# A reworked opening and one weighted sum for two norms, in a two-block transformer kernel on one core

## The chip, the core and the metric

The kernel runs on one core of a Trainium2 chip. The metric is the device time of one execution in microseconds (us); a version's time is the median of its runs. The matrix engine is called PE here, the vector engine DVE, the scalar engine ACT; SP is the engine that issues most loads, POOL the fourth compute engine.

## What is computed

Two transformer blocks follow each other on 256 tokens of width 1024. The parts that matter here:

```python
def rmsnorm(x, g):
    y = x * lax.rsqrt(jnp.mean(x * x, axis=-1, keepdims=True) + EPS)
    return y * g
# opening of the first block: modulation by a condition vector, then the norm and the projections
sh1, sc1, ... = jnp.split(silu(c) @ w_mod + b_mod, 6)          # the same for the context with c_ctx
hc = rmsnorm(xc, n1) * (1 + csc1) + csh1                       # 256 context tokens
h  = rmsnorm(x,  n1) * (1 + sc1)  + sh1                        # 256 tokens
q, k, v, ... = split(h @ w_in);  kc, vc = split(hc @ w_in[:, KV])
...                                                            # attention, convolution, PEER experts
# between the two blocks
x = rmsnorm(x, final_g)                                        # end of the first block
h = concatenate([meta, x])                                     # 16 meta tokens in front
n = rmsnorm(h, norm_mix)                                       # start of the second block
parts = split(n @ w_in_2)                                      # c_q, c_kv, k_pe, gq, ...
```

All data are float32. Everything is kept feature-major: 128 features on the partitions, 8 chunks `k` of them, tokens along the free dimension.

## The kernel before, in words

One program holds a hand-written instruction list for each engine; engines meet only at semaphores, and each works through its own list in order.

**Weights.** All weights come as units of 512 KB (128 x 1024) in one stream, in the order in which they are used. SP issues the loads (line 1871); a unit goes into a place of a ring as soon as what lay there is used up. In the front part, up to the first PEER, the ring has eight places (`FRONT_RING`, line 72), later four. `pe_tiles` (line 744) multiplies tile by tile: it waits until the unit has landed, until the input is ready (`t.ready`), and until the result three tiles back has been taken out of PSUM (`NPROJ`, line 58); then it issues 8 products, each two instructions of PE in float32.

**Opening.** ACT issues four loads: the small vectors, x, the context, and the common constants (`con`, with the identity matrix), then computes silu of the condition (lines 1947 to 1953). PE multiplies it with 16 `mod_row` units; each group of four units makes one row of 2 x 512 (shift and scale, for x and context). DVE takes each row out of PSUM (`take_mod_row`, line 876). `norm_x`, an object of the class `Norm` (line 779), makes the norm of x and context together: one Square over all 8 x 512 elements on ACT (line 819), 16 PE instructions with a matrix of ones that sum over features (line 836), scale and reciprocal on DVE (lines 846, 848), a root on ACT (line 823), then `apply_h1` (line 880) on DVE: all of x times the root (line 883), rows 2 and 3 taken, the wait for `mod_turned`, two small operations, and the modulation of x to `h1` in 8 pieces (line 893). ACT modulates the context's half in 8 pieces (`act_h1_context`, line 896). PE's order is: the first 8 `mod_row` tiles, the norm's sum, the other 8 tiles, then 16 small transposes of the rows (line 2057), then the group `kvq1` (lines 565 to 578): key tile over x and context (512 columns), four value tiles, four query tiles and 8 one-column modulation tiles, whose inputs ACT weighs (line 552) and DVE reduces (line 559). The first tile of `kvq1` waits for all of `h1`.

**Middle.** When the first PEER is done, DVE adds its halves into `resid` (line 1848) and counts each finished chunk in `peer_out`. After the first, ACT issues the loads of `con2`, the meta tokens and a small weight (lines 1967 to 1969). Then come two objects of `Norm`, one behind the other: `norm_final` squares `resid`, sums, inverts, roots and writes the normed x into `hin`; `norm_n2` does the same with `hin` (x and 16 meta tokens, 272 columns) and writes `n2`. DVE also copies the normed x back into `resid`. Only when all 8 chunks of `n2` are there does PE start the tiles `cq`, `ckv`, `kpe` and `gq` of the second block (line 677 on), which ACT takes.

The functions and lists that the change touches:

Of the kernel before, what the change touches and what calls it, by code (L numbers as in the profile page):

```python
# [26 lines left out]
ALU = mybir.AluOpType  # L27
# [222 lines left out]
class Tile:  # L250


    def __init__(self, unit, ready, pairs, rows, cols, engine, take):
        self.unit, self.ready, self.pairs, self.rows, self.cols = unit, ready, pairs, rows, cols
        self.engine, self.take = engine, take
        self.start, self.stop = True, True


def build(nc, stream, xT, ctxT, metaT, vectors, common, consts1, consts2, keys1, keys2, w_a2, out):
# [28 lines left out]
    scale2, _ = place("scale2", [P, KD])  # L288
    small, _ = place("small", [P, 32])
    half_gate, _ = place("half_gate", [P, KD])  # L290
    onesbuf, _ = place("onesbuf", [P, P])
    topbuf, _ = place("topbuf", [P, 2, TOPK])
    keybuf, _ = place("keybuf", [P, 2 * P])
# [268 lines left out]

    u0 = units["in_kvq"]
    weigh_here(2)
    tile("kvq1", u0[0], ("h1_ready", 2), std_pairs(u0[0], h1), P, T + CTX, "act", take_copy(k_raw))

    def v_pairs(u, src, t, n):
        return [(src[:, k, t:t + n], slot(u)[:, k * P:(k + 1) * P]) for k in range(KD)]

    for t in range(4):  # L570
        weigh_here((1, 0, 1, 0)[t])
        tile("kvq1", u0[1], ("h1_ready", 2), v_pairs(u0[1], h1, t * P, P), P, P, "act", take_copy(v_tok[:, t, :]))
    for j in range(4):
        weigh_here(1)
        tile("kvq1", u0[2 + j], ("h1_ready", 2), std_pairs(u0[2 + j], h1[:, :, 0:T]), P, T, "act",
             take_copy(q_raw[:, j, :]))
        for _ in range((0, 2, 2, 2)[j]):
            mod_tile("kvq1")
# [98 lines left out]
    group2("cq", cq_b, ("n2_ready", 1), nT, T)  # L677
    group2("ckv", ckv_b, ("n2_ready", 1), n2, TM)
    tile("kpe", units["kpe"][0], ("n2_ready", 1), std_pairs(units["kpe"][0], n2), P, TM, "act", take_copy(kpe_raw))
# [200 lines left out]
    def apply_h1(eng, root):  # L880

        rb = root.rearrange("p (o t) -> p o t", o=1).broadcast_to([P, KD, T + CTX])
        eng.tensor_tensor(xin, xin, rb, ALU.mult)
        take_mod_row(eng, 2)
        take_mod_row(eng, 3)
        eng.wait_ge(S("mod_turned"), 1)
        b = v_("b_mod", 0, 16).rearrange("p (n o) -> p n o", o=1).broadcast_to([P, 16, 2])
        chain(eng.tensor_tensor(mod[:, 0:16, :], ps[:, MOD_BANKS[0], 0:32].rearrange("p (n c) -> p n c", n=16), b, ALU.add), eng)
        g = v_("norm1", 0, 8).rearrange("p (n o) -> p n o", o=1).broadcast_to([P, 8, 2])
        chain(eng.scalar_tensor_tensor(scale1[:, :, :], mod[:, 8:16, :], 1.0, g, ALU.add, ALU.mult), eng)  # L890
        eng.drain().then_inc(S("scale1_ready"), 1)
        for k in range(KD):
            ins = eng.tensor_scalar(h1[:, k, 0:T], xin[:, k, 0:T], scale1[:, k, 0:1], mod[:, k, 0:1], ALU.mult, ALU.add)
        ins.then_inc(S("h1_ready"), 1)

    def act_h1_context(act):

        act.wait_ge(S("scale1_ready"), 1)
        for k in range(KD):
            ins = act.activation(h1[:, k, T:], xin[:, k, T:], ACT.Identity, bias=mod[:, k, 1:2], scale=scale1[:, k, 1:2])  # L900
        ins.then_inc(S("h1_ready"), 1)

    EARLY = 3

# [46 lines left out]
    def enter_act(act, b):  # L951

        for k in range(KD):
# [7 lines left out]
    norm_x = Norm(xin, sq1, KD, T + CTX, [list(range(KD))], ones, D, rs1,  # L961
                  [("x_loaded", 32), ("ones_ready", 1)], None, apply=apply_h1)
# [3 lines left out]
    norm_final = Norm(resid[:, :, :], sq2, KD, T, [list(range(KD))], ones, D, rs2, [],  # L966
                      lambda k: v_("final", k), dst=lambda k: hin[:, k, 0:T], done_each="x1_ready",
                      each=lambda k: ("peer_out", k + 1))
    norm_n2 = Norm(hin, sq2, KD, TM, [list(range(KD))], ones, D, rs2, [("meta_loaded", 16), ("norm_summed", 3)],
                   lambda k: v_("norm_mix", k), dst=lambda k: n2[:, k, :], done="n2_ready",  # L970
                   each=lambda k: ("x1_ready", k + 1))
# [892 lines left out]
    with nc.Block() as block:  # L1864
# [81 lines left out]
        def _(act):  # L1946
            act.dma_start(vec[:, :], vectors).then_inc(S("vec_loaded"), 16)
            act.dma_start(xin[:, :, 0:T], xT).then_inc(S("x_loaded"), 16)
            act.dma_start(xin[:, :, T:], ctxT).then_inc(S("x_loaded"), 16)
            act.dma_start(con[:, :], common).then_inc(S("common_loaded"), 16)  # L1950
# [19 lines left out]
            norm_final.act(act)  # L1970
            norm_n2.act(act)
# [23 lines left out]
        def _(dve):  # L1995
            dve_eng[0] = dve
            dve.wait_ge(S("vec_loaded"), 16)
            for g in range(2):
                take_mod_row(dve, g)
            norm_x.dve(dve)  # L2000
            take_tiles("dve", dve, group_of["kvq1"])
            dve.wait_ge(S("consts_loaded"), 32)
            rope_q1.dve(dve)
# [11 lines left out]
            norm_final.dve(dve)  # L2015
            dve.wait_ge(S("x1_ready"), KD)
            chain(dve.tensor_copy(resid[:, :, :], hin[:, :, 0:T]), dve)
            norm_n2.dve(dve)
            norm_cq.dve(dve)
            norm_ckv.dve(dve)  # L2020
            norm_kpe.dve(dve)
# [26 lines left out]
        @block.tensor  # L2048
        def _(pe):
            pe_tiles(pe, group_of["mod_a"][:8])  # L2050
            norm_x.pe(pe)
            pe_tiles(pe, group_of["mod_a"][8:])

            pe.wait_ge(S("mod_row_taken"), 4)
            pe.wait_ge(S("common_loaded"), 16)
            for n in range(16):
                mm = pe.transpose(ps[:, MOD_BANKS[0], 2 * n:2 * n + 2], mod_row[0:2, n * P:(n + 1) * P], ident[0:2, 0:2])
            mm.then_inc(S("mod_turned"), 1)
# [7 lines left out]
            pe_tiles(pe, group_of["out1"][-KD:])  # L2066
            norm_h2.pe(pe)
            peer_pe(pe, 1)
            pe.wait_ge(S("peer_out"), B_STAT[norm_final.g0 % 2] + 1)
            norm_final.pe(pe)  # L2070
            norm_n2.pe(pe)
            for g in ("cq", "ckv", "kpe", "gq"):
                pe_tiles(pe, group_of[g])
            norm_cq.pe(pe)
# [49 lines left out]
```

## Time and profile before

| | us |
|---|---|
| runs | 2475.23, 2468.50, 2468.41 |
| median of the runs | 2468.50 |
| the profiled execution: its own time | 2476.58 |
| the profiled execution: span from first to last instruction | 2474.70 |
| PE busy in the span | 2341.1 (95%) |
| granted PE clock, mean over the span | 0.982 of full speed |

The page covers one execution. Full speed of the PE clock is 2.4 GHz; the granted clock is given as a share of it, so 0.50 is 1.2 GHz. The view of windows gives, for a stretch of the span, the time each engine was busy; the timeline merges neighbours of one kind into one row (`x16`). The chain of waits goes back from the last instruction through whatever released each step.

### The profile page before, as it was taken

Reading aid. Unit: us, or ns where it says so; the run is one execution under the profiler, and the core shown is the slowest. Engines: PE = TensorE matmul, PEld = TensorE weight load, DVE = VectorE, ACT = ScalarE, POOL = GpSimd, SP = SyncE. Lnnn points to the kernel's source line nnn. Section 1 sums busy time; section 2 is a strip of 40 time slices with the busy share of each in tenths; the row PEclk is TensorE's granted clock in tenths of the full one; section 3 lists DMA queues with packets and bytes.
Section 4 is the critical chain, followed back from the end, with each engine's and each line's share of the span. In section 5 each row is a group of like instructions: output and inputs, shape, how many; then the busy total and the mean of one; then the engine's idle time right before and its main releaser. Section 6 shows DMA issues by size and latency. Waiting matters only on the chain.

```text
span 2474.7 us, 47019 instructions
## 1 busy us (share of the span) xinstructions
PE 2341.1 (95%) x14990; PEld 2089.3 (84%) x14990; DVE 1619.3 (65%) x3530; ACT 1219.7 (49%) x2592; POOL 423.6 (17%) x262
## 2 busy tenths in 40 slices
PE   7999999999996999999899999999999996999998
PEld 1777899999995888887777777789999996888887
DVE  2564448888759777777125674357888868777776
ACT  2455255555557555555123522045555557555554
POOL 0000000577661000000000000000366672000000
PEclk9999999999999999999999899999999999999999
DMA  7576445777771666665343323454677771566665
GB/s 273 208 227 211 162 162 170 181 184 184 181 170 19 207 209 209 210 210 178 102 145 120 111 77 99 146 173 161 182 184 178 187 180 29 183 214 213 211 213 165
DMA packets 190941, 422.64 MB, mean 171 GB/s; under 512 B 54256, under 2 KB 89328, under 8 KB 190208
## 3 DMA queue, kind: packets, MB, share of 16 engines
q1 hardware_dynamic: 149824, 413.73, 51.5%
q0 software_dynamic: 36864, 0.15, 4.8%
q10 hardware_dynamic: 4160, 7.64, 0.9%
q8 instruction: 44, 0.72, 0.1%
q14 instruction: 49, 0.40, 0.1%
HBM read 403.48 MB, written 17.96 MB: 170 GB/s over the span
## 4 chain that ended last, share of the span: by engine, by line
PE 88%; DVE 7%; issue 2%; ACT 2%; ACTq 0%; DVEq 0%; PEld 0%; PEldq 0%
PE ps L756 20%; PE ps L1411 19%; PE ps L1405 11%; PE ps L1406 11%; PE ps L1407 11%; PE ps L1412 10%; PE ps L836 2%; DVE gbuf L1656 1%; DVE arena L1690 1%; PE ps L1075 1%; PE ps L1097 1%; PE ps L1443 1%; DVE gbuf L848 0%; PE ps L1089 0%; PE ps L1681 0%
## 5 line engine op out<-in xcount | busy, mean ns | idle before, releaser
L1411 PE MATMUL ps<-csplit,hl 128*128 128x512 f32 x2048 | 719.9, 396 | 7.0 <-DVE hl L1730 7.0
L1624 POOL DMA_INDIRECT gates<-gbuf,picks_at x256 | 422.8, 1651 | 1640.2 <-DVEq L1593 1457.9
L1405 PE MATMUL ps<-hsplit,hl 128*128 128x256 f32 x2304 | 655.7, 285 | 9.6 <-DVE hsplit L945 4.6
L1406 PE MATMUL ps<-hsplit,hl 128*128 128x256 f32 x2304 | 653.9, 284 | 0.0
L1407 PE MATMUL ps<-hsplit,hl 128*128 128x256 f32 x2304 | 653.8, 284 | 0.0
L1412 PE MATMUL ps<-csplit,hl 128*128 128x256 f32 x2048 | 575.6, 281 | 0.0
L1482 ACT CAST hl<-ring 128x512 fp32r<-128x512 f32 x562 | 347.8, 621 | 356.6 <-PE ps L1407 353.1
L1485 DVE TENSOR_TENSOR hl<-ring,hl 128x512 fp32r<-128x512 f32 x562 | 389.8, 694 | 199.9 <-ACT hl L1482 189.8
L1411 PEld LDWEIGHTS ps<-csplit,hl 128*128 128x128 f32 x2048 | 385.3, 188 | 97.8 <-issue 7.3
L1405 PEld LDWEIGHTS ps<-hsplit,hl 128*128 128x128 f32 x2304 | 443.9, 193 | 11.2 <-issue 10.8
L1406 PEld LDWEIGHTS ps<-hsplit,hl 128*128 128x128 f32 x2304 | 444.5, 193 | 0.0
L1407 PEld LDWEIGHTS ps<-hsplit,hl 128*128 128x128 f32 x2304 | 444.3, 193 | 0.0
L1730 DVE TENSOR_TENSOR hl<-ring,hl 128x512 fp32r<-128x512 f32 x512 | 354.1, 692 | 75.5 <-ACT hl L1723 62.6
L1412 PEld LDWEIGHTS ps<-csplit,hl 128*128 128x128 f32 x2048 | 388.4, 190 | 0.0
L756 PE MATMUL ps<-arena,ring 128*128 128x256 f32 (+2 forms) x1496 | 348.5, 392 | 15.2 <-issue 8.3
L1723 ACT CAST hl<-ring 128x512 fp32r<-128x512 f32 x512 | 316.4, 619 | 80.5 <-PE ps L1412 80.5
L756 PEld LDWEIGHTS ps<-arena,ring 128*128 128x128 f32 x1496 | 288.0, 194 | 65.2 <-issue 24.0
L1722 ACT CAST csplit<-arena 128x256 fp32r (+1 forms) x256 | 104.2, 407 | 245.1 <-DVE arena L1700 233.4
L1727 DVE TENSOR_TENSOR csplit<-arena,csplit 128x256 fp32r<-128x256 f32 x256 | 108.9, 425 | 127.7 <-ACT csplit L1722 127.7
L1506 ACT ACTIVATE arena<-ps 128x256 f32<-128x256 f32 (+1 forms) x288 | 109.2, 379 | 10.5 <-PE ps L1407 10.5
L1681 PE MATMUL ps<-gbuf 128*128 128x128 f32 x512 | 69.1, 293 | 44.3 <-ACT gbuf L1669 26.1
L1681 PEld LDWEIGHTS ps<-gbuf 128*128 128x128 f32 x512 | 64.2, 205 | 49.2 <-issue 25.3
(204 smaller groups left out, 1959.8 us busy)
## 6 DMA issues: line engine op xcount, KB each, us to landing
ring<-stream SPq DMA_DIRECT2D x675, 512.0 KB
s_area<-stream SPq DMA_DIRECT2D x48, 512.0 KB, 4.6
gates<-zeros SPq DMA_DIRECT2D x32, 512.0 KB, 5.1
gring<-gates SPq DMA_DIRECT2D x256, 64.0 KB, 3.0
gates<-gbuf,picks_at POOLq DMA_INDIRECT x256
arena<-keys ACTq DMA_DIRECT2D x2, 1024.0 KB, 5.0
gbuf<-consts ACTq DMA_DIRECT2D x1, 1120.0 KB, 5.1
arena<-xT ACTq DMA_DIRECT2D x1, 1024.0 KB, 12.9
```

The lines of the kernel that those rows point to most:

```text
L756: mm = pe.matmul(ps[0:t.rows, t.bank, 0:t.cols], lhs, rhs, start=(t.start and i == 0), stop=(t.stop and i == last))
L1405: pe.matmul(out_ap, w[0], m[0], start=start, stop=False)
L1406: pe.matmul(out_ap, w[1], m[0], start=False, stop=False)
L1407: return pe.matmul(out_ap, w[0], m[1], start=False, stop=stop)
L1411: pe.matmul(ps[:, bank, :], w_hi, m_both, start=start, stop=False)
L1412: return pe.matmul(ps[:, bank, 0:T], w_lo, m_both[:, 0, :], start=False, stop=stop)
L1482: eng.copy(hl[:, hslot, 0, :], raw).then_inc(S("split_hi"), 1)
L1485: eng.tensor_tensor(hl[:, hslot, 1, :], raw, hl[:, hslot, 0, :].bitcast(F32), ALU.subtract)\
L1624: pool.indirect_dma_start(out=cells, out_offset=bass.IndirectOffsetOnAxis(ap=picks_at[:, i, c:c + 1], axis=0), in_=gates[:, i, c:c + 1], i ...
L1681: mm = pe.matmul(e_banks(slot_)[:, t * P:(t + 1) * P], hot1[:, slot_, t, :], hot2[:, slot_, t, :], start=True, stop=True)
L1723: eng.copy(hl[:, hslot, 0, :], slot(unit)[:, part]).then_inc(S("split_hi"), 1)
L1730: eng.tensor_tensor(hl[:, hslot, 1, :], slot(unit)[:, part], hl[:, hslot, 0, :].bitcast(F32), ALU.subtract).then_inc(S("split_lo"), 1)
```

## The change

In the opening: the common constants are loaded after silu instead of before it; x and context get semaphores of their own; ACT squares them in two halves, DVE adds the 8 chunks of squares of each half in three steps, and PE sums with one product instead of 8; rows are transposed in four groups of four, the first after the first 8 tiles, the second after the next four; `h1` is counted chunk by chunk, and the key tile waits for each chunk in turn (`each`). In the middle: `norm_final` and `norm_n2` become one object `Twice`. Since the second norm's mean of squares is a sum over the first norm's input with weights, `n2` = x · final_g · norm_mix · (mean(x²(final_g² + EPS)) + EPS²)^(-1/2); ACT squares with `twice_w[:, 0]` = sqrt(final_g² + EPS) as a scale, and the first norm's own sum is made afterwards, for `resid` alone. The weights are made once, in the opening, behind `h1`. The ring of eight is the same in both kernels.

```diff
     tile("kvq1", u0[0], None, std_pairs(u0[0], h1), P, T + CTX, "act", take_copy(k_raw))
+    tiles[-1].each = ("h1_x", "h1_context")
...
+    group2("cq", cq_b, None, nT, T)
+    tiles[group_of["cq"][0]].each = ("n2_ready",)
+    group2("ckv", ckv_b, ("n2_meta", 1), n2, TM)
...
             for i, (lhs, rhs) in enumerate(t.pairs):
+                for name in t.each:
+                    wait(pe, name, i + 1)
...
+    class NormX:
...
+        def act(self, act):
+            for name, a, b in (("x_loaded", 0, T), ("context_loaded", T, T + CTX)):
+                act.wait_ge(S(name), 16)
+                act.activation(sq1[:, :, a:b], xin[:, :, a:b], ACT.Square).then_inc(S("x_squared"), 1)
+            act.wait_ge(S("norm_inverted"), 1)
+            act.sqrt(self.root, self.root).then_inc(S("norm_rooted"), 1)
...
+        def dve_presum(self, dve):
+            for half, (a, b) in enumerate(((0, T), (T, T + CTX))):
+                dve.wait_ge(S("x_squared"), half + 1)
+                chain(dve.tensor_tensor(sq1[:, 0:4, a:b], sq1[:, 0:4, a:b], sq1[:, 4:8, a:b], ALU.add), dve)
+                chain(dve.tensor_tensor(sq1[:, 0:2, a:b], sq1[:, 0:2, a:b], sq1[:, 2:4, a:b], ALU.add), dve)
+                ins = dve.tensor_tensor(sq1[:, 0, a:b], sq1[:, 0, a:b], sq1[:, 1, a:b], ALU.add)
+            ins.then_inc(S("norm_squared"), 1)
...
+    def pe_turn_row(pe, g):
+        pe.wait_ge(S("mod_row_taken"), g + 1)
+        for n in range(4 * g, 4 * g + 4):
+            mm = pe.transpose(ps[:, MOD_BANKS[0], 2 * n:2 * n + 2], mod_row[0:2, n * P:(n + 1) * P], ident[0:2, 0:2])
+        mm.then_inc(S("mod_turned"), 1)
...
+    class Twice:
...
+        def weights_act(self, act):
+            act.wait_ge(S("twice_squared"), 1)
+            act.sqrt(twice_w[:, 0, :], twice_w[:, 0, :]).then_inc(S("twice_ready"), 1)
...
+        def act(self, act):
+            act.wait_ge(S("twice_ready"), 1)
+            act.wait_ge(S("meta_loaded"), 16)
+            act.activation(sq2[:, :, T:TM], hin[:, :, T:TM], ACT.Square)
+            for k in range(KD):
+                act.wait_ge(S("peer_out"), k + 1)
+                act.activation(sq2[:, k, 0:T], resid[:, k, :], ACT.Square, scale=twice_w[:, 0, k:k + 1])\
+                   .then_inc(S("norm_squared"), 1)
+            act.activation(hin[:, :, 0:T], resid[:, :, :], ACT.Square).then_inc(S("norm_squared"), 1)
+            for n, r in enumerate((self.both, self.once)):
+                act.wait_ge(S("norm_inverted"), self.g0 + n + 1)
+                act.sqrt(r, r).then_inc(S("norm_rooted"), 1)
+        def pe(self, pe):
...
+            for k in range(KD):
+                pe.wait_ge(S("norm_squared"), self.s0 + k + 1)
+                mm = pe.matmul(ps[:, B_STAT[self.g0 % 2], 0:TM], ones, sq2[:, k, :], start=(k == 0), stop=(k == KD - 1))
+            mm.then_inc(S("norm_summed"), 1)
+            pe.wait_ge(S("norm_squared"), self.s0 + KD + 1)
+            for k in range(KD):
+                mm = pe.matmul(ps[:, B_STAT[(self.g0 + 1) % 2], 0:T], ones, hin[:, k, 0:T], start=(k == 0), stop=(k == KD - 1))
+            mm.then_inc(S("norm_summed"), 1)
+        def dve(self, dve):
...
+            dve.reciprocal(both, both).then_inc(S("norm_inverted"), 1)
+            dve.wait_ge(S("norm_rooted"), self.g0 + 1)
+            for k in range(KD):
+                dve.scalar_tensor_tensor(n2[:, k, 0:T], resid[:, k, :], twice_w[:, 1, k:k + 1], both[:, 0:T],
+                                         ALU.mult, ALU.mult).then_inc(S("n2_ready"), 1)
...
             act.activation(silu_c, cond, ACT.Silu).then_inc(S("silu_ready"), 1)
+            act.dma_start(con[:, :], common).then_inc(S("common_loaded"), 16)
             norm_x.act(act)
             act_h1_context(act)
 
+            twice.weights_act(act)
             act.dma_start(con1, consts1).then_inc(S("consts_loaded"), 16)
...
-            for g in range(2):
-                take_mod_row(dve, g)
+            take_mod_row(dve, 0)
+            norm_x.dve_presum(dve)
+            take_mod_row(dve, 1)
             norm_x.dve(dve)
+            twice.weights_dve(dve)
...
             pe_tiles(pe, group_of["mod_a"][:8])
+            pe.wait_ge(S("common_loaded"), 16)
+            pe_turn_row(pe, 0)
             norm_x.pe(pe)
-            pe_tiles(pe, group_of["mod_a"][8:])
...
+            pe_tiles(pe, group_of["mod_a"][8:12])
+            pe_turn_row(pe, 1)
+            pe_tiles(pe, group_of["mod_a"][12:])
+            pe_turn_row(pe, 2)
+            pe_turn_row(pe, 3)
             pe_tiles(pe, group_of["kvq1"])
```

## Rows read from the trace of the kernel before

**Rows 1.** The page's part 4, chain that ended last, by engine.
```profile
PE 88%; DVE 7%; issue 2%; ACT 2%; ACTq 0%; DVEq 0%; PEld 0%; PEldq 0%
```

**Rows 2.** Timeline of the opening: start, duration, engine, line, output and inputs, [idle before, releaser].
```profile
2.56 7.79 ACTq L1950 DMA_DIRECT2D con<-common  x1
...
12.04 10.00 PE L756 MATMUL ps<-ring,gbuf 128*2 128x512 f32 x16 [12.04 <-ACT gbuf L1953]
...
19.98 3.62 ACT L819 ACTIVATE arena<-arena 128x4096 f32<-128x4096 f32 x1 [8.08 <-DMA arena<-ctxT]
...
28.83 7.13 PE L836 MATMUL ps<-arena,onesbuf 128*128 128x512 f32 x16
...
35.90 7.03 PE L756 MATMUL ps<-ring,gbuf 128*2 128x512 f32 x16
...
36.84 3.35 DVE L848 RECIPROCAL gbuf<-gbuf 128x512 f32<-128x512 f32 x1
...
40.89 4.43 DVE L883 TENSOR_TENSOR arena<-arena,gbuf 128x4096 f32<-128x4096 f32 x1 [0.70 <-ACT gbuf L823]
...
49.83 0.68 DVE L878 COPY arena<-ps 2x512 f32<-2x512 f32 x1 [3.93 <-PE ps L756]
...
50.56 1.15 PE L2057 MATMUL ps<-con,arena 2*128 2x2 f32 x16 [0.77 <-DVE arena L878]
...
52.29 2.67 DVE L893 TENSOR_SCALAR arena<-arena,scale,mod 128x256 f32<-128x256 f32 x8
...
52.74 3.53 ACT L900 ACTIVATE arena<-arena,mod,scale 128x256 f32<-128x256 f32 x7
...
56.41 10.09 PE L756 MATMUL ps<-arena,ring 128*128 128x512 f32 x16 [4.70 <-ACT arena L900]
```

**Rows 3.** DMA view, loads issued by ACT; last: us from issue to landing.
```profile
arena<-xT ACTq DMA_DIRECT2D x1, 1024.0 KB, 12.9
arena<-ctxT ACTq DMA_DIRECT2D x1, 1024.0 KB, 18.1
...
con<-common ACTq DMA_DIRECT2D x1, 224.0 KB, 19.1
vec<-vectors ACTq DMA_DIRECT2D x1, 69.5 KB, 1.9
arena<-metaT ACTq DMA_DIRECT2D x1, 64.0 KB, 5.4
```

**Rows 4.** DMA queues in 0 to 12 us: packets, MB, share (q1 SP's, q10 ACT's).
```profile
q1 hardware_dynamic: 698, 2.60, 58.6%
q10 hardware_dynamic: 1138, 1.09, 27.0%
```

**Rows 5.** Windows: stretch, length, PE, PEld, DVE, ACT, POOL busy, PE clock, DMA share, GB/s.
```profile
52.00:54.00 2.00, 0.00 (x0) 0.00 (x0) 1.86 (x7) 1.77 (x4) 0.00 (x0) 0.55 0.80 270
...
1164.00:1165.00 1.00, 1.00 (x5) 0.90 (x6) 1.00 (x4) 0.92 (x4) 0.00 (x0) 1.00 1.01 430
...
1172.00:1173.00 1.00, 1.00 (x3) 0.77 (x4) 1.00 (x3) 1.00 (x3) 0.00 (x0) 0.50 0.00 0
```

**Rows 6.** Timeline of the middle, columns as in rows 2.
```profile
1161.98 0.58 ACTq L1968 DMA_DIRECT2D arena<-metaT  x1
...
1163.31 1.83 ACT L819 ACTIVATE arena<-resid 128x256 f32<-128x256 f32 x5 [5.58 <-DVE resid L1848]
...
1163.96 3.93 PE L836 MATMUL ps<-arena,onesbuf 128*128 128x256 f32 x16 [1.24 <-DVE resid L1848]
...
1171.80 5.57 PE L836 MATMUL ps<-arena,onesbuf 128*128 128x272 f32 x16 [3.91 <-ACT arena L819]
...
1177.98 1.85 DVE L848 RECIPROCAL gbuf<-gbuf 128x272 f32<-128x272 f32 x1
...
1180.33 3.39 DVE L863 SCALAR_TENSOR_TENSOR arena<-arena,vec,gbuf 128x272 f32<-128x272 f32 x8 [0.50 <-ACT gbuf L823]
...
1183.82 37.88 PE L756 MATMUL ps<-arena,ring 128*128 128x256 f32 x160 [6.45 <-issue]
...
1190.02 0.37 ACT L492 COPY arena<-ps 128x256 f32<-128x256 f32 x1 [9.72 <-PE ps L756]
```

More of the change, by code:

```diff
@@ L256, in __init__ @@
         self.start, self.stop = True, True
+        self.each = ()
 def build(nc, stream, xT, ctxT, metaT, vectors, common, consts1, consts2, keys1, keys2, w_a2, out):
@@ L290, in build @@
     half_gate, _ = place("half_gate", [P, KD])
+    twice_w, _ = place("twice_w", [P, 2, KD])
     onesbuf, _ = place("onesbuf", [P, P])
@@ L564, in build @@
     weigh_here(2)
-    tile("kvq1", u0[0], ("h1_ready", 2), std_pairs(u0[0], h1), P, T + CTX, "act", take_copy(k_raw))
+    tile("kvq1", u0[0], None, std_pairs(u0[0], h1), P, T + CTX, "act", take_copy(k_raw))
+    tiles[-1].each = ("h1_x", "h1_context")
     def v_pairs(u, src, t, n):
@@ L571, in build @@
         weigh_here((1, 0, 1, 0)[t])
-        tile("kvq1", u0[1], ("h1_ready", 2), v_pairs(u0[1], h1, t * P, P), P, P, "act", take_copy(v_tok[:, t, :]))
+        tile("kvq1", u0[1], None, v_pairs(u0[1], h1, t * P, P), P, P, "act", take_copy(v_tok[:, t, :]))
     for j in range(4):
         weigh_here(1)
-        tile("kvq1", u0[2 + j], ("h1_ready", 2), std_pairs(u0[2 + j], h1[:, :, 0:T]), P, T, "act",
+        tile("kvq1", u0[2 + j], None, std_pairs(u0[2 + j], h1[:, :, 0:T]), P, T, "act",
              take_copy(q_raw[:, j, :]))
@@ L676, in build @@
     nT = n2[:, :, 0:T]
[L677 to L679 removed]
+    group2("cq", cq_b, None, nT, T)
+    tiles[group_of["cq"][0]].each = ("n2_ready",)
+    group2("ckv", ckv_b, ("n2_meta", 1), n2, TM)
+    tile("kpe", units["kpe"][0], None, std_pairs(units["kpe"][0], n2), P, TM, "act", take_copy(kpe_raw))
     c_taken = taken["act"]
@@ L899, in act_h1_context @@
         for k in range(KD):
-            ins = act.activation(h1[:, k, T:], xin[:, k, T:], ACT.Identity, bias=mod[:, k, 1:2], scale=scale1[:, k, 1:2])
-        ins.then_inc(S("h1_ready"), 1)
+            act.activation(h1[:, k, T:], xin[:, k, T:], ACT.Identity, bias=mod[:, k, 1:2], scale=scale1[:, k, 1:2])\
+               .then_inc(S("h1_context"), 1)
     EARLY = 3
@@ L959, in enter_act, with __init__ @@
             ins.then_inc(S("hsplit_hi"), 1)
-    norm_x = Norm(xin, sq1, KD, T + CTX, [list(range(KD))], ones, D, rs1,
-                  [("x_loaded", 32), ("ones_ready", 1)], None, apply=apply_h1)
+    class NormX:
+        def __init__(self):
+            norm_count[0] += 1
+            norm_count[1] += 1
+            norm_count[2] += 1
+            self.root = rs1[:, 0, :]
+        def act(self, act):
[12 more added lines that the diff above has]
+        def pe(self, pe):
+            pe.wait_ge(S("ones_ready"), 1)
+            pe.wait_ge(S("norm_squared"), 1)
+            pe.matmul(ps[:, B_STAT[0], :], ones, sq1[:, 0, :], start=True, stop=True).then_inc(S("norm_summed"), 1)
+        def dve(self, dve):
+            dve.wait_ge(S("norm_summed"), 1)
+            chain(dve.tensor_scalar(self.root, ps[:, B_STAT[0], :], 1.0 / D, EPS, ALU.mult, ALU.add), dve)
+            dve.reciprocal(self.root, self.root).then_inc(S("norm_inverted"), 1)
+            dve.wait_ge(S("norm_rooted"), 1)
+            apply_h1(dve, self.root)
+    norm_x = NormX()
+    def pe_turn_row(pe, g):
[3 more added lines that the diff above has]
+        mm.then_inc(S("mod_turned"), 1)
     out1_taken = tiles[group_of["out1"][-1]].seq
@@ L965, in build, with __init__, weights_dve, pe @@
                    apply=enter_peer(1, lambda k: scale2[:, k:k + 1]), before_square=before_square(1), each=lambda k: ("taken_dve", out1_taken - KD + k + 1))
[L966 to L971, printed above, removed]
+    class Twice:
+        def __init__(self):
+            self.id, self.g0, self.s0 = norm_count
+            norm_count[0] += 2
+            norm_count[1] += 2
+            norm_count[2] += KD + 1
+            self.both = rs2[:, self.g0 % 2, 0:TM]
+            self.once = rs2[:, (self.g0 + 1) % 2, 0:T]
+        def weights_dve(self, dve):
+            g = v_("final", 0, KD)
+            chain(dve.tensor_tensor(twice_w[:, 0, :], g, g, ALU.mult), dve)
+            dve.tensor_scalar(twice_w[:, 0, :], twice_w[:, 0, :], EPS, None, ALU.add).then_inc(S("twice_squared"), 1)
+            dve.tensor_tensor(twice_w[:, 1, :], g, v_("norm_mix", 0, KD), ALU.mult)
+        def weights_act(self, act):
[13 more added lines that the diff above has]
+                act.sqrt(r, r).then_inc(S("norm_rooted"), 1)
+        def pe(self, pe):
+            pe.wait_ge(S("peer_out"), B_STAT[self.g0 % 2] + 1)
+            for k in range(KD):
[6 more added lines that the diff above has]
+            mm.then_inc(S("norm_summed"), 1)
+        def dve(self, dve):
+            sums, once_sums = [ps[:, B_STAT[(self.g0 + n) % 2], :] for n in range(2)]
+            both, once = self.both, self.once
+            dve.wait_ge(S("norm_summed"), self.g0 + 1)
+            dve.tensor_scalar(both[:, T:TM], sums[:, T:TM], 1.0 / D, EPS, ALU.mult, ALU.add)
+            chain(dve.tensor_scalar(both[:, 0:T], sums[:, 0:T], 1.0 / D, EPS * EPS, ALU.mult, ALU.add), dve)
+            dve.reciprocal(both, both).then_inc(S("norm_inverted"), 1)
[3 more added lines that the diff above has]
+                                         ALU.mult, ALU.mult).then_inc(S("n2_ready"), 1)
+            for k in range(KD):
+                ins = dve.scalar_tensor_tensor(n2[:, k, T:TM], hin[:, k, T:TM], v_("norm_mix", k), both[:, T:TM],
+                                               ALU.mult, ALU.mult)
+            ins.then_inc(S("n2_meta"), 1)
+            dve.wait_ge(S("norm_summed"), self.g0 + 2)
+            chain(dve.tensor_scalar(once, once_sums[:, 0:T], 1.0 / D, EPS, ALU.mult, ALU.add), dve)
+            dve.reciprocal(once, once).then_inc(S("norm_inverted"), 1)
+            dve.wait_ge(S("norm_rooted"), self.g0 + 2)
+            for k in range(KD):
+                ins = dve.scalar_tensor_tensor(resid[:, k, :], resid[:, k, :], v_("final", k), once, ALU.mult, ALU.mult)
+            chain(ins, dve)
@@ L2014, in _ @@
             peer_dve(dve, 1)
[L2015 to L2018, printed above, removed]
+            twice.dve(dve)
             norm_cq.dve(dve)
```

22 lines of the change are left out of this document (7 added, 15 removed).

## Prediction

> **What bounds the kernel now.** First the chain of waits: PE is on it for 88% of the span [rows 1], so PE's work moves in time with whatever delays it, and a stall is worth its length wherever PE then runs without a break. So I looked for stretches in which PE stands still or waits at a known point, in the timeline, and found the two that the change touches. In the opening [rows 2], PE begins only at 12.04, ends the last `mod_row` tile at 49.81 (DVE takes the row at 49.83), and begins the first `kvq1` tile at 56.41, after 4.7 us without work. In the middle [rows 6], PE ends the second sum at 1177.37 (1171.80 + 5.57) and begins `cq` at 1183.82, after 6.45 us. Behind both points PE works without a long gap (160 instructions in 37.88 us) [rows 6], which is why I take what is won there as won at the end. Last the windows, for the granted clock [rows 5]: 0.55 in 52 to 54 and 0.50 in 1172 to 1173; so after both kinds of stall PE also starts at 1.2 GHz.
>
> **The opening.** Today's order of events: ACT's issue of `con` holds its queue from 2.56 to 10.35, and PE's first product comes 1.69 us after that (table load, silu, a semaphore) [rows 2]. The vectors landed 1.9 us after their issue, the first of all [rows 3], so long before. With `con` behind silu, PE may begin at about 2.6 + 1.7 = 4.3, if its first unit is there. How early a unit lands no row shows. In 12 us SP's queue moved 2.60 MB, five units of 0.524 MB [rows 4]; evenly spread that is one in 1.9 to 2.4 us, and the first at about 4.8. The bounds are 4.3 and today's 12.04, and I take 4.8, which the five units of rows 4 demand. Eight tiles are 32 instructions; at full clock 16 of them take 7.1 us (the sum of rows 2, 28.83 to 35.96, is 16 of the same 512 columns), at the start 10.0 [rows 2]. So they end at about 4.8 + 10.0 + 7.0 = 21.8 instead of 28.8.
>
> That is not yet the gain, as the norm stands next on PE's list. The context's landing starts the square at 19.98 [rows 2], and I leave it there: SP's queue was busy all that time before too. Its half of the square is half of 3.62, 1.9 with the fixed part: 21.9. The three adds cover 1024 + 512 + 256 elements of a partition; line 883 does 4096 in 4.43 [rows 2], so 1.08 ns each, 1.94, and with the start of three instructions about 2.3 (bounds 1.9 and 3.0): 24.2. x's half is done before that. `con` lands at 2.56 + 19.1 = 21.7 [rows 2, 3], ahead of this, so the first four transposes cost nothing: they lie in the wait for the adds. One product (two instructions, 0.9) ends at 25.2. Before, the sum ended at 35.96: **10.8 us** earlier, of which the smaller sum alone is 6.2.
>
> Then 8 tiles, 13.9 before (35.90 to 49.81), and four transposes between them (a quarter of 1.15): 25.2 + 13.9 + 0.3 = 39.4 [rows 2]. Loads don't stop this: 16 units, x, the context and `con` are 10.7 MB; at the 307 GB/s of the first 12 us (3.69 MB, start-up included) [rows 4], the last is in at 35, and it is needed at 37.7. DVE and ACT are in time too: from the sum through scale, reciprocal (3.35), root and product (4.43) it is 9.4 (35.96 to 45.32) [rows 2], so 34.6. If that cover is gone, each us of delay beyond 39.4 is on the path. From 39.4: row 3 taken 0.73 (49.83 to 50.56), four transposes 0.3, two small operations of DVE 0.58 (51.71 to 52.29) [rows 2]: `h1` begins at 41.0. Before, it was 52.29, and 2.5 after the last tile instead of 1.6.
>
> The key tile now starts with the first chunk: ACT's piece about 0.55, a semaphore 0.15: 41.7 instead of 56.41, **14.7 us**. The further pieces come every 0.50 (3.53 for 7) [rows 2], while PE needs 0.86 for a chunk's two instructions: PE isn't held. The weights for the middle add one small root on ACT and three small operations on DVE behind `h1`, and the loads behind them on ACT's queue start a few us later relative to `h1`. Those are for rope, over 30 us on; ACT's first weighing is done with less slack before the key tile is to be taken, but still about when PE ends it, and PE can go two tiles further by the ring of three banks. I cost all of this at 0, and 1 to 2 us if ACT gets behind.
>
> The clock: the key tile took 10.09, a sum of the same 16 at full clock 7.13 [rows 2], so a start at half clock cost 3.0. In the new order PE has no large products from 39.4 to 41.7 and only transposes between. Before, the clock fell between 52 and 54, some 2 to 3 us after the last tile, although 16 transposes stood there [rows 2, 5]. It can go either way here, so I take half, 1.5 us (bounds 0 and 3.0). **Opening: 14.7 + 1.5 = 16.2 us**, between 12 and 18.
>
> **The middle.** Before, the squares of `resid` start at 1163.31, at the pace of DVE's adds, and the first sum ends at 1167.9 (1163.96 + 3.93) [rows 6]. Now they stand behind the wait for the meta tokens, whose load is issued at 1161.98 and lands 5.4 later, at 1167.4 [rows 3, 6]. One little square (0.3), then 8 with a pitch of 0.37 (1.83 for 5) to 0.50 (with two pointers) [rows 2, 6], say 0.44: the first ends at 1168.2, the last at 1171.2. What was hidden behind the adds now costs some 3.5 us. PE stood since 1162.7 (1.24 before that sum), so I take the sum of 16 x 272 columns as the one that followed a 3.91 us gap: 5.57 [rows 6]. It ends at 1173.8 (1171.7 if the clock stays up). From sum to the first 0.49 piece of `n2`, as today from 1177.37 to 1180.33, 2.96 [rows 6], and 0.15 for the extra small operation: 1176.9, then 1177.4. PE meanwhile makes the second, now single, sum: its square (1.9) is done at 1173.0, 16 products at full clock take 3.5: 1177.3. So PE starts `cq` at 1177.5, warm, and paced by 0.42 of DVE or 0.44 of PE: the tile ends at 1181.0 against 1190.02 [rows 6]. The second norm's own first tile lost 2.7 us to half clock (6.2 against 3.5), which is in this. **Middle: 9.0 us**, between 6.5 and 11. DVE's later root for `resid` and its 8 products run beside 37.88 us of PE's tiles; the copy of `resid` goes, beside other work as well.
>
> One rule speaks against the change. The row at 1172 shows 0.50 after 3.91 us of idling, the one at 1164 shows 1.00 after 1.24 [rows 5], and the new wait makes the gap at this place 5.4. The Trainium skill, TensorE: Matmul & The Clock Gate, section "Why this matters for your kernels", tells us to leave no long idle gaps between bursts of matmuls, since the clock goes back to half. By that rule the sum here is the 9.0 above; by the row at 1164 it would be about 0.8 more.
>
> **The sum** is 25.2 us. The profiled execution took 2476.58 (span 2474.70), so 2451.4 against itself. The runs lie at 2468.4 (two) and 2475.2 (one), the profiled one near the upper; against the median of 2468.5 it is **2443.3**.
>
> **Rivals.**
> *A later context.* SP's units 9 to 16 are asked for from about 8 us on instead of 15.6, and take bandwidth while the context loads. If all eight went first, the context would be in at 34 (10.5 MB at 307 GB/s) and the total 2457.6; if half of them, 27.4, 7.4 us later, and the norm with it: 17.8 us in all, 2450.7, which I take. For it: ACT's queue got only 1.09 of 3.69 MB [rows 4]. Against: SP's queue had work all the time before too, so the shares needn't change. Decided by a landing after 22. Chance 0.14.
> *A middle without gain.* If the weighted squares took the two-pointer pitch, the clock stayed low in both sums (16 x 0.43 for the second), and `cq` waited for that, PE would begin at about 1180.7 and, still slow, end the tile at 1187: 3 instead of 9, 2449. Against: a sum of 5.57 brings the clock up. Chance 0.08.
> *The same gain, another level.* If the changed kernel's median falls on the upper of the two levels, 2450. Chance 0.08.
> *Slower: PE held at 1.2 GHz.* The new order cuts PE's work into short bursts, with gaps for the adds, for row 3 and for the meta tokens. If the clock isn't raised between 4.8 and the end of `kvq1`, 32 tile instructions cost 27.4 instead of 17 and then 13.9, and some 30 us of `kvq1` double: 24 + 30 us, less the 25 won: 29 slower, 2497. It decides once half clock lasts over 50 us longer than before. Against: in each row where PE works on, the speed comes back within 10 us. Chance 0.02.
> *Nothing new.* Both wins meet a wait that is fixed in time later, 2466 to 2470. The chain has none such [rows 1]. Chance 0.03.
>
> **How the numbers follow.** The forecast keeps 0.65. Its own range is 2438 to 2450. The two rivals that leave a part of the gain end near 2451, and most of the step between the levels on top of 2450 makes 2456; a clock that never falls in the opening, with an early `cq`, down to 2435; so 2435 to 2456. A measurement of this kernel can tell about 0.3% (7.4 us) from no change. Faster by more: all but the last two rivals, 0.95, of which I take off 0.02 for what I have overlooked: 0.93. Same 0.04, slower 0.03.
>
> **What would show it.** PE's first product at 4 to 6 and its first `kvq1` product near 42; the single sum near 25; `con` landing before the adds end. In the middle, PE's sum from 1168 on, squares behind the meta tokens, the second sum under DVE's path, and `cq` some 6 us earlier with its first tile at 3.5 us instead of 6.2. Wrong would be: a context that lands after 22, PE waiting for units 9 to 16, `h1` waiting for DVE's product instead of for row 3, or `cq` held by the second sum.

## The result and the profile after

The changed kernel takes 2462.81 us (median of 20 runs, 2455.16 to 2470.38), the kernel before, run beside it, 2476.39 (median of 20, 2467.76 to 2484.17): ratio 0.9948, 95% interval 0.9937 to 0.9959, or 13.6 us less. The forecast was 25.2 less. The three runs shown ahead, median 2468.5, lay low: runs of both kernels fall on levels some 7 us apart (last section), so stages are compared within profiled executions below. Those have spans of 2474.7 and 2461.2 us, 13.5 apart.

The changed kernel's page first: PE is busy as long a share of the span, and stands in the chain of waits with the same share, as before [rows 1].

```profile
span 2461.2 us, 47005 instructions
...
PE 2334.5 (95%) x14976; PEld 2086.7 (85%) x14976; DVE 1623.7 (66%) x3547; ACT 1219.2 (50%) x2588; POOL 423.4 (17%) x262
...
PE 88%; DVE 7%; ACT 2%; issue 2%; DMA 1%; DVEq 0%; PEld 0%; ACTq 0%; PEldq 0%
```

The opening in the changed kernel's timeline, to be laid beside [rows 2]:

```profile
2.63 7.28 ACTq L2069 DMA_DIRECT2D con<-common  x1
...
4.90 8.62 PE L762 MATMUL ps<-ring,gbuf 128*2 128x512 f32 x16 [4.90 <-DMA ring<-stream]
...
8.40 5.48 SPq L1987 DMA_DIRECT2D ring<-stream  x4
...
13.36 7.03 PE L762 MATMUL ps<-s_area,gbuf 128*2 128x512 f32 x16
...
25.94 1.91 ACT L981 ACTIVATE arena<-arena 128x2048 f32<-128x2048 f32 x1 [10.38 <-DMA arena<-ctxT]
...
27.83 0.58 PE L1010 MATMUL ps<-con,arena 2*128 2x2 f32 x4 [7.45 <-DMA con<-common]
...
30.44 2.05 PE L996 MATMUL ps<-arena,onesbuf 128*128 128x512 f32 x2 [2.03 <-DVE arena L990]
...
32.42 8.51 PE L762 MATMUL ps<-ring,gbuf 128*2 128x512 f32 x16
...
49.98 2.67 DVE L899 TENSOR_SCALAR arena<-arena,scale,mod 128x256 f32<-128x256 f32 x8
...
50.67 7.11 PE L762 MATMUL ps<-arena,ring 128*128 128x512 f32 x16 [1.27 <-ACT arena L906]
...
57.61 2.62 PE L762 MATMUL ps<-ring,arena 128*128 128x128 f32 x22
```

PE begins at 4.90 and has eight tiles done at 20.4, but the context's square begins only at 25.94 (before: 19.98), and PE stands still nearly all the time from 20.4 to 30.4. `h1` begins at 49.98 (before: 52.29), the key tile at 50.67 (before: 56.41, and 10.09 long instead of 7.11).

The windows of the same kernel give the clock (the third number from the end) around that gap, and the DMA's rate at the end of the line:

```profile
22.00:24.00 2.00, 0.00 (x0) 0.00 (x0) 0.00 (x0) 0.00 (x0) 0.00 (x0) 1.00 1.04 393
24.00:26.00 2.00, 0.00 (x0) 0.00 (x0) 0.00 (x0) 0.06 (x1) 0.00 (x0) 0.80 1.05 401
...
30.00:32.00 2.00, 1.56 (x2) 0.50 (x2) 0.88 (x2) 0.00 (x0) 0.00 (x0) 0.50 0.02 6
...
34.00:36.00 2.00, 2.00 (x4) 0.34 (x3) 2.00 (x1) 0.00 (x0) 0.00 (x0) 0.64 0.00 0
36.00:38.00 2.00, 2.00 (x6) 0.42 (x5) 1.30 (x2) 0.63 (x1) 0.00 (x0) 1.00 0.44 166
```

PE has stood still since 20.4; the clock is still 1.00 in 22 to 24, falls between 24 and 26, and is 0.50 when the single sum comes. So the sum takes 2.05, and the next four tiles take 8.51 instead of 7.03. The transfers run at about 400 GB/s, go on for some 2 us after the constants are in (27.83), and then stop.

The transfers by queue (q1 is SP's, q10 ACT's; packets, bytes, share of the 16 DMA engines), from 4 to 20 us, in the changed kernel:

```profile
q1 hardware_dynamic: 1276, 4.64, 73.6%
q10 hardware_dynamic: 1669, 1.69, 30.7%
```

and in the kernel before:

```profile
q1 hardware_dynamic: 1085, 3.92, 62.3%
q10 hardware_dynamic: 2206, 2.31, 42.4%
```

The sum is nearly the same (6.33 and 6.23 MB). SP's queue moved 0.72 MB more, ACT's, which carries the context, 0.62 less. The difference lies in the last 4 us of this stretch. From 16 to 20 us, in the changed kernel:

```profile
q1 hardware_dynamic: 334, 1.24, 78.8%
q10 hardware_dynamic: 335, 0.34, 25.0%
```

and in the kernel before:

```profile
q10 hardware_dynamic: 861, 0.95, 71.6%
q1 hardware_dynamic: 149, 0.54, 35.1%
```

From 8 us on, as long as both queues have work, they move equally many packets (338 and 341 from 8 to 12 us, 334 and 335 here), and SP's carry 3.7 KB each, ACT's 1 KB; so ACT's queue moves only 0.34 MB in 4 us. In the kernel before SP's queue runs nearly dry after 16 us, and ACT's moves 0.95. In the changed kernel SP's queue never does. Here is SP's queue up to the time at which the context is in, 0 to 26 us in the changed kernel and 0 to 20 in the kernel before:

```profile
q1 hardware_dynamic: 1885, 6.88, 69.0%
...
q1 hardware_dynamic: 1193, 4.36, 57.8%
```

That is 2.5 MB more, nearly five units, ahead of the context's last bytes. At the 0.395 MB/us of all transfers from 4 to 20 us they take 6.4 us; the square moved by 6.0.

The middle in the changed kernel's timeline, against [rows 6]:

```profile
1147.85 0.59 ACTq L2085 DMA_DIRECT2D arena<-metaT  x1
...
1153.28 0.31 ACT L1043 ACTIVATE arena<-arena 128x128 f32<-128x128 f32 x1 [9.61 <-DMA arena<-metaT]
1153.49 3.29 ACT L1046 ACTIVATE arena<-resid,twice_w 128x256 f32<-128x256 f32 x8
...
1154.13 6.02 PE L1057 MATMUL ps<-arena,onesbuf 128*128 128x272 f32 x16 [5.58 <-ACT arena L1046]
...
1159.99 3.62 PE L1061 MATMUL ps<-arena,onesbuf 128*128 128x256 f32 x16
...
1160.73 1.85 DVE L1070 RECIPROCAL gbuf<-gbuf 128x272 f32<-128x272 f32 x1
...
1163.70 14.49 PE L762 MATMUL ps<-arena,ring 128*128 128x256 f32 x65
```

The squares wait for the meta tokens, the first sum is slow after a gap of 5.58, the second lies under DVE's work, and `cq` follows it without a gap. From DVE's first add of the PEER's halves to ACT's third copy of a `cq` tile it is 28.18 us, against 36.63 before.

The spans' whole difference of −13.5: to the first value tile −8.73 (57.61 against 66.34), the middle −8.45, and +3.7 in code that the change doesn't touch (last section).

### The profile page after: what moved, and what is told of

It reads as the page before. It is cut to its first block, busy times and chain, and to the rows that moved or that the text cites. A ratio compares the mean times of both kernels' runs of the same rounds, so it can differ in the third digit from the quotient of the medians.

```text
span 2461.2 us, 47005 instructions
## 1 busy us (share of the span) xinstructions
PE 2334.5 (95%) x14976; PEld 2086.7 (85%) x14976; DVE 1623.7 (66%) x3547; ACT 1219.2 (50%) x2588; POOL 423.4 (17%) x262
## 4 chain that ended last, share of the span: by engine, by line
PE 88%; DVE 7%; ACT 2%; issue 2%; DMA 1%; DVEq 0%; PEld 0%; ACTq 0%; PEldq 0%
PE ps L1527 19%; PE ps L762 19%; PE ps L1521 11%; PE ps L1522 11%; PE ps L1523 11%; PE ps L1528 10%; DVE arena L1806 1%; PE ps L1191 1%; DVE gbuf L1772 1%; DMA arena<-ctxT 1%; PE ps L1213 1%; PE ps L842 1%; PE ps L1797 1%; PE ps L1559 1%; PE ps L1205 0%
```

## The experiments

All edits are to the changed kernel. Each is timed beside the kernel before, whose medians in the three sets were 2475.96 (first four), 2474.08 (next four) and 2476.50 (last three); a ratio is to those. The intervals of most of these ratios overlap, so what an edit is worth is read from the stages of one profiled execution each. The stages scatter as well. In the experiments that leave the opening's loads as they are (third, fourth, fifth and seventh) the context's square began at 26.92 to 27.54, and in the three of them that keep the opening's order the first value tile at 59.09 to 59.39. The changed kernel's own profile has 25.94 and 57.61, so it lies at the early end. The middle, where it was left alone, took 27.68 to 29.66 us.

**SP's ninth unit held back until the context is in.**

```diff
+                if u == FRONT_RING:
+                    sp.wait_ge(S("context_loaded"), 16)
                 load(u)
```

> The changed kernel, with SP waiting for the context's landing before it asks for the ninth unit. Theory (loads): in the changed kernel the context lands at 25.9 us instead of 19.9 because PE, begun earlier, frees ring places earlier and SP's loads of units 9 to 16 take bandwidth; held back, the context lands at about 19 (6.3 MB at the 0.395 MB per us of the changed kernel's windows), the single sum ends by 25, PE's clock stays up, h1 begins near 41 to 42 instead of 49.9 and the key tile ends near 49.5 instead of 57.6: some 8 us faster than the changed kernel. Rival (units late): the held units now come late, PE waits for them, and h1 stays between 48 and 50: no faster than the changed kernel.

Measured: 2454.40 us, ratio 0.9915 (0.9891 to 0.9939). The timeline of this kernel:

```profile
20.27 1.91 ACT L981 ACTIVATE arena<-arena 128x2048 f32<-128x2048 f32 x1 [3.52 <-DMA arena<-ctxT]
...
24.77 1.10 PE L996 MATMUL ps<-arena,onesbuf 128*128 128x512 f32 x2 [3.37 <-DVE arena L990]
...
25.80 8.72 PE L762 MATMUL ps<-ring,gbuf 128*2 128x512 f32 x16
...
44.25 7.10 PE L762 MATMUL ps<-arena,ring 128*128 128x512 f32 x16 [1.27 <-ACT arena L906]
```

The square is back at 20.27, the sum at 24.77 and at full clock, the key tile 6.4 us earlier. So SP's additional units delay the context, and they weren't missed: no tile waits for one. The expected 8 shrank to 6.4 as the clock still fell behind the sum (0.50 granted in 26 to 28, and 8.72 for the four tiles).

**Constants ahead of silu again.**

```diff
+            act.dma_start(con[:, :], common).then_inc(S("common_loaded"), 16)
             act.wait_ge(S("vec_loaded"), 16)
```

(and its old place, behind silu, taken away)

> The changed kernel, with the load of the common constants put back ahead of silu, as before the change. Theory (loads): PE begins at 12.0 again, so the ninth unit is asked for near 15.6 and the context lands at 19.9; adds done at 24.3, first eight tiles end at 28.8, the single sum by 30, without a fall of the clock, h1 near 45.5 instead of 49.9: 3 to 5 us faster than the changed kernel although PE begins 7 us later. Rival (the early begin is the gain): the eight tiles end 8 us later than in the changed kernel and everything with them: 5 to 8 us slower than the changed kernel.

Measured: 2458.84 us, ratio 0.9940 (0.9916 to 0.9963). The timeline:

```profile
11.74 8.79 PE L762 MATMUL ps<-ring,gbuf 128*2 128x512 f32 x16 [11.74 <-ACT gbuf L2069]
...
20.37 1.91 ACT L981 ACTIVATE arena<-arena 128x2048 f32<-128x2048 f32 x1 [4.62 <-DMA arena<-ctxT]
...
45.49 8.80 PE L762 MATMUL ps<-arena,ring 128*128 128x512 f32 x16 [1.26 <-ACT arena L906]
```

PE begins 6.8 us later and is at the key tile 5.2 us earlier, at the value tiles 3.5 earlier. With a late PE the ring stays full, SP asks for the ninth unit at 15.35 instead of 8.40, and the context lands nearly as in the kernel before (square at 20.37 against 19.98). In the traces PE's early start, with the loads in the changed kernel's order, costs 3.5 us instead of winning any; by their ratios (0.9940 and 0.9948) the two kernels can't be told apart.

**The new opening with the middle of before** (`Twice` replaced by `norm_final` and `norm_n2`).

> The opening of the changed kernel with the middle of the kernel before (two norms one behind the other). Theory: key tile ends at 57.6 as in the changed kernel, 8.7 us ahead of before, some 7.6 of it left at 110 us, and the middle from the end of PEER's adds to the third cq tile takes the 36.6 us it took before: 7 to 8.5 us faster than before. Rival (the opening's gain is lost later): under 3 us.

Measured: 2469.21 us, ratio 0.9977 (0.9959 to 0.9995), 6.8 less than before by the medians. Value tiles begin at 59.09, 7.25 earlier than before; the middle takes 36.53, as before (36.63). So the opening's gain lasts to the end and does not hang on the new middle. The new middle without the new opening was not run; that the two gains add up is read from the stages.

**Meta tokens asked for ahead of `con2`.**

```diff
-            act.dma_start(con2, consts2).then_inc(S("consts2_loaded"), 16)
             act.dma_start(hin[:, :, T:TM], metaT).then_inc(S("meta_loaded"), 16)
+            act.dma_start(con2, consts2).then_inc(S("consts2_loaded"), 16)
```

> The changed kernel, with the meta tokens' load issued ahead of the second block's constants instead of behind them. Theory (the squares wait for the meta tokens): they land about 2 us after issue instead of 5.4, the squares keep the pace of the adds, the first sum ends about 1.3 us after the last add instead of 7.6, at full clock, and cq begins about 5 us earlier relative to the adds: 5 us faster than the changed kernel. Rival (the second sum or DVE's reciprocal takes the wait's place): cq begins at most 2 us earlier.

Measured: 2458.54 us, ratio 0.9925 (0.9901 to 0.9949); the middle 24.51, 3.7 less. The tokens landed 2.5 us after their issue instead of 5.3, and the gap ahead of the sum fell from 5.58 to 2.30, but the sum still took 5.59. What is missing from the expected 5 is mostly the clock, 0.56 of full speed in 1160 to 1162; the seventh experiment has the same sum in 4.08.

**The single sum behind the twelfth tile.**

```diff
-            norm_x.pe(pe)
             pe_tiles(pe, group_of["mod_a"][8:12])
+            norm_x.pe(pe)
```

> The changed kernel, loads as they are, with the single sum moved on PE's list from behind the 8th to behind the 12th modulation tile. Theory (the late context costs because the sum stands ahead of tiles that could run): the context still lands at 26 to 27.5 and the adds end at 30 to 32, but PE works on tiles 9 to 12 meanwhile; h1 begins at 43 to 45 instead of 49.9, the key tile ends 5 to 7 us earlier than in the changed kernel. Rival (the loads bound the opening anyway): PE waits for units 9 to 12, and h1 stays at 48 to 50.

Measured: 2462.48 us, ratio 0.9956 (0.9931 to 0.9982): no gain. The timeline shows why:

```profile
29.08 0.58 PE L1010 MATMUL ps<-con,arena 2*128 2x2 f32 x4 [8.60 <-DMA con<-common]
29.60 9.96 PE L762 MATMUL ps<-ring,gbuf 128*2 128x512 f32 x16
...
39.49 1.12 PE L996 MATMUL ps<-arena,onesbuf 128*128 128x512 f32 x2
```

On PE's list the first turned rows stand ahead of the four tiles, and they need the constants, which land behind the context. The wait that I moved away had another one in front of it.

**Held, with the sum behind the tenth tile** (the first edit; tiles 9 and 10, sum, tiles 11 and 12).

> The first experiment's hold of the ninth unit, with the sum behind the 10th tile. Theory: the gap of 3.4 us before the sum is filled by two tiles, PE's clock no longer falls, h1 begins at 38.5 to 40 instead of 43.6: 3.5 to 5 us faster than with the hold alone. Rival (DVE's product or units 9 and 10 take over as the last wait): at most 1 us.

Measured: 2455.64 us, ratio 0.9928 (0.9904 to 0.9951). The context is in time (20.74); now PE waits 2.37 for the ninth unit. The key tile begins at 42.05, 2.2 before that of the first experiment instead of 3.5 to 5, and only 0.5 of it is left at the value tiles, as the clock fell at the key tile (8.80). Both texts were partly right: the gap was filled, and the rival's unit 9 became the next wait.

**Meta tokens asked for before the first finished chunk.**

```diff
+            act.dma_start(hin[:, :, T:TM], metaT).then_inc(S("meta_loaded"), 16)
             act.wait_ge(S("peer_out"), 1)
             act.dma_start(con2, consts2).then_inc(S("consts2_loaded"), 16)
-            act.dma_start(hin[:, :, T:TM], metaT).then_inc(S("meta_loaded"), 16)
```

> The changed kernel, with the meta tokens' load issued before ACT's wait for the first finished chunk. Theory: the tokens are there when the first chunk is, the squares keep the pace of the adds, the first sum ends about 1.3 us after the last add and at full clock, and the third cq copy comes 21 to 22 us after the first add (28.2 in the changed kernel, 24.5 with the load merely moved ahead of the constants). Rival (the clock falls anyway or the second sum takes over): 24 or more.

Measured: 2452.57 us, ratio 0.9911 (0.9885 to 0.9937); the middle 22.89 instead of 28.18. The timeline:

```profile
1149.92 4.08 PE L1057 MATMUL ps<-arena,onesbuf 128*128 128x272 f32 x16 [1.28 <-DVE resid L1964]
...
1155.01 3.72 PE L1061 MATMUL ps<-arena,onesbuf 128*128 128x256 f32 x16 [1.02 <-ACT arena L1048]
...
1158.57 13.73 PE L762 MATMUL ps<-arena,ring 128*128 128x256 f32 x62
```

The sum starts after a gap of 1.28, runs at the pace of the adds and at full clock. So the wait for the meta tokens costs the changed kernel 5.3 us. The 22.89 lie between the expected 21 to 22 and the rival's 24, since the rival's second sum is next in line: it is held by ACT's square.

**All three together** (held, sum behind the tenth, meta tokens early).

> Hold of the ninth unit, sum behind the 10th tile, meta tokens early: the savings add up, 6.4 + 4 + 6.5 = about 17 us below the changed kernel, about 30 below before (ratio near 0.988). If one of them only moves a wait, less by that one's share.

Measured: 2446.81 us, ratio 0.9896 (0.9875 to 0.9918). Value tiles at 48.70, the middle 22.88. That is 16.0 below the changed kernel by the medians, 12.9 by the two ratios (0.0052 of some 2475); the stages give 8.9 + 5.3 = 14.2, where 17 were expected. The opening has the sixth experiment's edits, yet here the clock stayed up at the key tile (7.11 instead of 8.80): in these traces that 1.7 us comes and goes from one execution to the next.

**Two units let ahead of the context** (the first edit with `FRONT_RING + 2`).

> The changed kernel, with SP waiting for the context before the eleventh unit, so that two of the eight competing units go ahead of it. Theory (bytes of SP's queue ahead of the context): holding all eight gave a square of the context at 20.3, holding none 25.9; two let through put it at 21 to 22.5, and the key tile begins at 44 to 46. Rival (any early request disturbs it alike, by the order in which the queues are served): 24 or later.

Measured: 2456.09 us, ratio 0.9906 (0.9880 to 0.9933). The square begins at 23.10: later than expected (21 to 22.5), between 20.27 with no unit ahead and 25.94 with all. Two units are 1.05 MB, which at the 0.395 MB/us of all transfers from 4 to 20 (6.33 MB) take 2.7 us; the square moved by 2.8. So the two units cost the context about their own transfer time, although they were asked for after it. Three other kernels agree: the square began at 20.74 and 20.41 with all units held (sixth and eighth experiment) and at 23.24 with two let ahead (tenth). Key tile at 47.62, later than the expected 44 to 46.

**All three, with two units let ahead.**

> The best version so far (hold, sum behind the 10th tile, meta tokens early) with the hold at the eleventh instead of the ninth unit. Theory: units 9 and 10 are there when PE ends the first eight tiles near 21, so the 2.4 us in which PE waited for the ninth unit go, and the sum (adds done at 25.5 to 26.5) ends by 27.5 instead of 28.8: key tile begins at 40 to 41 instead of 41.8. Rival (the adds, later by what the two units cost the context, take it back): 41.5 to 43.

Measured: 2450.55 us, ratio 0.9888 (0.9862 to 0.9914), the key tile at 42.10: within the rival's 41.5 to 43, though not by the adds alone that it named. The units came in time, but now the constants did not (PE waits 1.89 for them). The ninth tile begins at 24.12; it began at 24.13 in the sixth experiment and at 23.84 in the eighth, with all held. The two versions can't be told apart.

**Constants ahead of the context, which is loaded after silu; the sum behind the twelfth tile.**

> The kernel with the sum behind the 12th tile once more, with the loads of the common constants and of the context exchanged on ACT's queue (constants before silu, context after it). In that kernel PE stood 8.6 us, not at the sum but at the first turned rows, for the constants, which landed behind the context. Theory (two waits, one behind the other): now the constants land by 17, PE runs tiles 9 to 12 while the context is on its way, and h1 begins at 43 to 45 instead of 52.0, the key tile near 45. Rival (the loads bound the opening anyway): h1 at 48 or later.

Measured: 2455.97 us, ratio 0.9919 (0.9887 to 0.9951). PE turns the rows at 21.46 and runs tiles 9 to 12 at 21.79 without a gap, as expected. But the context came still later, square at 29.68, and PE stood 5.36 in front of the sum. `h1` begins at 47.69, just short of the rival's 48, and the key tile at 48.38, 4.4 earlier than in the fifth experiment but not near 45: closer to the rival, since the context's load took over as the last wait.

## Why the prediction was right in its direction and wrong in size

*PE's start.* Right: 4.90 where 4.8 was taken. The eight tiles end at 20.4 where it was 21.8, as the first four took 8.62 and not 10.0.

*The context's landing.* This step failed: "The context's landing starts the square at 19.98, and I leave it there: SP's queue was busy all that time before too." SP's queue was busy, but with eight units; then the ring was full, SP asked for the ninth only at 15.64, and from 16 to 20 its queue moved 0.54 MB and left the DMA engines to the context. An early PE frees places early, so SP asks for it at 8.40, and that unit and its followers share the DMA engines with a context that was asked for before them. The square moved by 6.0 us (6.9 to 7.6 in the experiments with the same loads). The hold and its dose of two units show this, and the constants' return to the front does by another way. The rival "A later context" described it, down to its sign (a landing after 22), with half of the units ahead and 7.4 us; I gave it 0.14, though I had worked out myself that units 9 to 16 would be asked for from 8 us on. Its 17.8 us in all lie close to the stages' 17.2, partly by luck: its 7.4 was a delay of the context alone, where the traces have 6.0 and a balance of gains and losses by the clock.

*The adds.* Right: 1.23 + 0.69 + 0.42 = 2.34 where 2.3 was taken.

*What the later landing drags along.* From the forecast's sum end to the measured one it is 7.2 us: the 6.0, and 1.15 as the sum ran at half clock. The four tiles behind it lost 1.5, the way to the key tile another 0.3, and there 1.5 came back, since the clock did not fall (I had charged half of a cold start). So 16.2 − 7.2 − 1.8 + 1.5 = 8.7 us, as the traces have it. The 1.5 is luck: in the seventh experiment, whose opening is the same, the clock fell there (key tile 8.80). With the first value tiles of the third, fourth and seventh experiments the opening wins 7.0 to 7.3 us against the one profile of the kernel before. `con`, which lies behind the context on the queue, came 6.1 later than forecast (27.8 for 21.7), but still ahead of the end of the adds (30.3): the first four transposes cost nothing, as forecast.

*The middle.* Right: 8.45 where 9.0 was taken. The wait for the meta tokens, their slow sum after the gap (6.02, taken 5.57), the second sum in DVE's cover and the warm `cq` are all in the rows. In six experiments with the same middle the gain against the one profile of the kernel before is 7.0 to 9.0. In the changed kernel the granted clock is 0.50 in 1152 to 1158; in the seventh experiment, with the gap cut to 1.28, it is 1.00 all through the middle. On the rule of the Trainium skill to leave no long gaps between bursts of matmuls (TensorE: Matmul & The Clock Gate, "Why this matters for your kernels") the trace agrees at this place: 5.58 us without work, then 16 products in 6.02; with the gap cut to 1.28 the same 16 take 4.08.

*The base.* The forecast was counted from 2468.5, the median of three runs, and the median of 20 runs is 2476.39. From that, 25.2 less would be 2451.2, and the stages' 17.2 less 2459.2; the median lies 3.6 above this, about what the rest of the profiled spans shows, though a part of that changes from run to run (next section but one). So of the 19.5 us between the forecast of 2443.3 and the measured 2462.81, 7.9 are the base, 8.0 the stages, nearly all of it the context's landing and what it drags along, and 3.6 the rest.

## What to carry to other kernels

When an engine is made to start earlier, everything that its progress releases starts earlier too: write down which loads it sets free, and what they will share the DMA engines with, before leaving a landing time where it was. Here a transfer that something waits for was best protected by holding the transfers that nobody needed yet, with one wait (key tile at 44.25, against 45.49 with the constants first); moving the waiter helps only if nothing else that waits stands ahead of it. A small load that a fused computation pulls onto the path belongs well ahead of the work that it joins.

## What the runs showed that I had not expected

**Two paces of a loop at the same clock.** In 200 us of each PEER's second long loop, in the kernel before (first and second PEER; the columns are busy time and count of PE, PEld, DVE, ACT, POOL, then clock, DMA share and GB/s):

```profile
880.00:1080.00 200.00, 200.00 (x1134) 173.50 (x1133) 141.70 (x283) 109.56 (x213) 0.00 (x0) 1.00 0.66 209
2190.00:2390.00 200.00, 200.00 (x1156) 176.34 (x1155) 144.84 (x289) 111.91 (x217) 0.00 (x0) 1.00 0.67 213
```

and in the changed kernel:

```profile
880.00:1080.00 200.00, 200.00 (x1156) 176.34 (x1155) 144.50 (x290) 111.84 (x217) 0.00 (x0) 1.00 0.66 213
2190.00:2390.00 200.00, 200.00 (x1133) 173.46 (x1132) 141.90 (x283) 109.85 (x213) 0.00 (x0) 1.00 0.65 209
```

PE does 1156 instructions or 1134, 1.9% apart, always busy, at a clock shown as 1.00. Over a whole loop of some 360 us that is about 7 us: −5.5 in the first, +6.8 in the second between these two profiles. In the profiles of the first four experiments the first loop was slow, as in the kernel before, in five of the others the second, in two neither (one of them the shortest run of all, the tenth's 2434.68). It fits the levels of the run times, 7 us apart. Nothing was tried on what sets the pace; it stays open.

**The same gap, with and without a fall of the clock.** In the second block both kernels have a gap of 2.48 us in front of the same two products. In the changed kernel:

```profile
1260.01 0.70 PE L842 MATMUL ps<-arena,onesbuf 128*128 128x256 f32 x2 [2.48 <-ACT arena L825]
1260.55 5.36 PE L762 MATMUL ps<-ring,arena 128*128 128x128 f32 x32
```

and in the kernel before:

```profile
1282.60 0.70 PE L836 MATMUL ps<-arena,onesbuf 128*128 128x256 f32 x2 [2.48 <-ACT arena L819]
1283.13 3.73 PE L756 MATMUL ps<-ring,arena 128*128 128x128 f32 x32
```

The clock some 2 us after the gap, in the changed kernel and in the kernel before:

```profile
1262.00:1264.00 2.00, 2.00 (x11) 2.00 (x11) 1.06 (x1) 0.46 (x2) 0.00 (x0) 0.50 0.11 43
...
1284.00:1286.00 2.00, 2.00 (x20) 2.00 (x19) 1.65 (x1) 0.32 (x1) 0.00 (x0) 1.00 0.39 150
```

It fell to 0.50 in the one, and not in the other; what decides it was not tried. From the third `cq` copy to the second PEER it is 2.2 us longer in the changed kernel (428.5 against 426.3); of that the first 32 products account for 1.6. Over the experiments this stretch took between 422.5 and 428.6. Of the +3.7 in untouched code, the loops' paces are +1.3, this stretch +2.2, all else +0.2.
